# Padding the short value products of an attention stage to 128 rows, with their result columns contiguous

## What was changed

The tile of the new sample values gets 128 partitions instead of 8, and GpSimd zeroes it in each layer (and, once, the third block of the prompt values) before ScalarE copies the 8 (16) real rows in; ScalarE waits for that. The second matmul of each value product in C and D then runs over 128 rows. In D each sequence's 64 result columns become contiguous, and ScalarE's copy out of PSUM reads them in the other order.

```diff
-        vnew = at("vnew", [SS, SB, P], F32, I_)
+        vnew = at("vnew", [P, SB, P], F32, I_)
...
-            first = 2 * P if kind == "C" else TP + 16 * i
-            return qkx[:, 0:KD, first:first + 16], o[:, 0:P].rearrange("p (h s) -> p h s", h=KD)
+            if kind == "C":
+                return qkx[:, 0:KD, 2 * P:TP], o[:, 0:P].rearrange("p (h s) -> p h s", h=KD)
+            first = TP + 2 * SS * i
+            return (qkx[:, 0:KD, first:first + 2 * SS].rearrange("p h (b s) -> p h b s", b=2),
+                    o[:, 0:P].rearrange("p (b h s) -> p h b s", b=2, h=KD))
...
+                pool.wait_ge(pe_chunk, BASE[l] + N_U)
+                if l == 0:
+                    pool.memset(vp[:, 2, :], 0.0).then_inc(v_zero, 1)
+                pool.memset(vnew[:, :, :], 0.0).then_inc(v_zero, 1)
+
...
-                pool.dma_start(o_vs[l, WIN - SS:WIN], vnew[:, :, :]).then_inc(kv_out_done, 16)
+                pool.dma_start(o_vs[l, WIN - SS:WIN], vnew[0:SS, :, :]).then_inc(kv_out_done, 16)
...
                 act.wait_ge(vt_mm, l + 1)
+                act.wait_ge(v_zero, l + 2)
                 copy(vp[:, 0:2, :], ps[6][:, 0:256].rearrange("p (t n) -> p t n", t=2)).then_inc(v_ready, 1)
                 copy(vp[0:TP - 256, 2, :], ps[6][0:TP - 256, 256:384]).then_inc(v_ready, 1)
-                copy(vnew[:, 0:4, :], ps[5][0:SS, :].rearrange("p (b n) -> p b n", b=4)).then_inc(v_ready, 1)
-                copy(vnew[:, 4:8, :], ps[7][0:SS, :].rearrange("p (b n) -> p b n", b=4)).then_inc(v_ready, 1)
+                copy(vnew[0:SS, 0:4, :], ps[5][0:SS, :].rearrange("p (b n) -> p b n", b=4)).then_inc(v_ready, 1)
+                copy(vnew[0:SS, 4:8, :], ps[7][0:SS, :].rearrange("p (b n) -> p b n", b=4)).then_inc(v_ready, 1)
...
                         elif kind == "C":
-                            few = TP - 256
                             mm(ps[7][r, 0:128], vp[:, 1, r], pt[q][:, g, :], start=True, stop=False)
-                            ins = mm(ps[7][r, 0:128], vp[0:few, 2, r], pt[q][0:few, 2 + g, :], start=False, stop=True)
+                            ins = mm(ps[7][r, 0:128], vp[:, 2, r], pt[q][:, 2 + g, :], start=False, stop=True)
                         else:
                             for i in range(2):
                                 b = 2 * k + i
-                                out = ps[7][r, 0:128].rearrange("p (h i s) -> p h i s", i=2, s=SS)[:, :, i, :]
+                                out = ps[7][r, 64 * i:64 * i + 64]
                                 mm(out, vc[:, b, r], pt[q][:, i, r], start=True, stop=False)
-                                ins = mm(out, vnew[:, b, r], pt[q][0:SS, 2 + i, r], start=False, stop=True)
+                                ins = mm(out, vnew[:, b, r], pt[q][:, 2 + i, r], start=False, stop=True)
```

More of the change, by code:

```diff
@@ L256, in build_step @@
         qt_ready = sem("qt_ready")
-        k_ready, vt_mm, v_ready = sem("k_ready"), sem("vt_mm"), sem("v_ready")
+        k_ready, vt_mm, v_ready, v_zero = sem("k_ready"), sem("vt_mm"), sem("v_ready"), sem("v_zero")
         yr_ready, gates_ready = sem("yr_ready"), sem("gates_ready")
```

## The computation

```python
def cached_window_attention(q, k, v, cache_k, cache_v, sinks):
    b, s_new = q.shape[0], q.shape[1]
    kk = jnp.concatenate([cache_k.astype(k.dtype), k], axis=1)
    vv = jnp.concatenate([cache_v.astype(v.dtype), v], axis=1)
    ...
    s = jnp.einsum('bqkgd,bskd->bkgqs', qg, kk, preferred_element_type=jnp.float32) * ATT_SCALE
    p = sink_softmax(s, mask, sinks.reshape(N_KV_HEADS, GROUP).astype(jnp.float32))
    o = jnp.einsum('bkgqs,bskd->bqkgd', p.astype(vv.dtype), vv).reshape(b, s_new, ATT_W)
```

## The kernel as it stood

| what | value |
|---|---|
| time, median of 3 runs | 1448.24 us (1447.2 to 1449.54) |
| profiled execution: time, span | 1444.89 us, 1443.1 us |
| TensorE matmul busy | 1390.0 us (96%) |
| VectorE busy | 1086.1 us (75%) |
| ScalarE busy | 830.5 us (58%) |
| GpSimd busy | 157.9 us (11%) |
| chain that ended last | PE 79%, DVE 12%, issue 4%, ACT 3%, DMA 1% |
| mean granted TensorE clock | 0.992 of full |

### One profiled run, no edit

One profiled execution on the slowest core, in us unless ns is written; L12 is line 12 of the kernel. 1 busy time (PEld: TensorE's weight loads), 2 busy tenths in 40 slices (PEclk: granted clock), 3 DMA queues, 4 the chain that ended last, 5 costly groups with the idle time before them and its releaser, 6 DMA issues.

```text
span 1443.1 us, 24031 instructions
## 1 busy us (share of the span) xinstructions
PE 1390.0 (96%) x8252; PEld 1268.8 (88%) x8252; DVE 1086.1 (75%) x1597; ACT 830.5 (58%) x1224; POOL 157.9 (11%) x175
## 2 busy tenths in 40 slices
PE   6999999899999999999999998998999999999996
PEld 6988899899999999999888998986888888888884
DVE  5678776967666664465787669665999999989996
ACT  4355557734433333343555576255888888888883
POOL 2000002401000000001000025021120121021000
PEclk9999999999999999999999999998999999999998
DMA  6443335344544444444432444477999999999991
GB/s 236 132 138 92 94 116 150 118 147 141 176 139 142 144 145 143 140 140 146 124 100 88 130 133 125 145 289 260 384 397 386 403 373 372 400 377 374 388 327 53
DMA packets 83688, 299.86 MB, mean 208 GB/s; under 512 B 9616, under 2 KB 10896, under 8 KB 83600
## 3 DMA queue, kind: packets, MB, share of 16 engines
q1 hardware_dynamic: 78192, 279.96, 55.7%
q0 software_dynamic: 5408, 18.72, 4.2%
HBM read 287.07 MB, written 11.58 MB: 207 GB/s over the span
## 4 chain that ended last, share of the span: by engine, by line
PE 79%; DVE 12%; issue 4%; ACT 3%; DMA 1%; POOL 0%; DVEq 0%; ACTq 0%; POOLq 0%
PE ps L1392 17%; PE ps L1394 17%; PE ps L1393 17%; PE ps L1683 7%; PE ps L1687 7%; PE ps L1684 7%; DVE mwlo L945 3%; DVE wlo L880 3%; ACT whi L531 1%; PE ps L1491 1%; PE ps L1507 1%; DVE hs L1093 1%; ACT mwhi L531 1%; PE ps L1467 1%; PE ps L1516 1%
## 5 line engine op out<-in xcount | busy, mean ns | idle before, releaser
L880 DVE TENSOR_TENSOR wlo<-raw,whi 128x1024 fp32r<-128x1024 f32 x232 | 288.5, 1244 | 185.3 <-ACT whi L531 184.6
L531 ACT ACTIVATE whi<-raw 128x1024 fp32r<-128x1024 f32 x216 | 228.5, 1058 | 336.3 <-PE ps L1394 332.9
L945 DVE TENSOR_TENSOR mwlo<-mraw,mwhi 128x1024 fp32r<-128x1024 f32 x293 | 348.7, 1222 | 37.4 <-ACT mwhi L531 32.7
L531 ACT ACTIVATE mwhi<-mraw 128x1024 fp32r<-128x1024 f32 x293 | 307.3, 1060 | 62.1 <-PE ps L1687 61.6
L1392 PE MATMUL ps<-xuh,whi 128*128 128x336 f32 x576 | 184.6, 320 | 11.9 <-DVE xul L892 7.5
L1393 PE MATMUL ps<-xul,whi 128*128 128x336 f32 x576 | 182.7, 317 | 0.0
L1394 PE MATMUL ps<-xuh,wlo 128*128 128x336 f32 x576 | 182.5, 317 | 0.0
L1392 PE MATMUL ps<-xnh,whi 128*128 128x336 f32 x544 | 176.7, 325 | 4.8 <-DVE wlo L880 4.0
L1394 PE MATMUL ps<-xnh,wlo 128*128 128x336 f32 x544 | 172.4, 317 | 0.0
L1393 PE MATMUL ps<-xnl,whi 128*128 128x336 f32 x544 | 172.1, 316 | 0.0
L1683 PE MATMUL ps<-mwhi,xeh 128*128 128x512 f32 x384 | 153.2, 399 | 0.0
(11 more groups left out here) (308 smaller groups left out, 2672.9 us busy)
## 6 DMA issues: line engine op xcount, KB each, us to landing
mraw<-w_moe SPq DMA_DIRECT2D x295, 512.0 KB, 8.1
raw<-w_mix SPq DMA_DIRECT2D x160, 512.0 KB, 3.6
raw<-w_ffn SPq DMA_DIRECT2D x72, 512.0 KB, 3.6
x<-x_in SPq DMA_DIRECT2D x4, 336.0 KB, 5.0
tok_d<-xt POOLq DMA_DIRECT2D x6, 224.0 KB, 5.1
ysum_d<-zero POOLq DMA_DIRECT2D x3, 448.0 KB, 10.5
ysum<-ysum_d POOLq DMA_DIRECT2D x3, 448.0 KB, 10.0
o_y<-nt SPq DMA_DIRECT2D x8, 168.0 KB, 1.9
```

The lines of the kernel that those rows point to most:

```text
L531: return nc.scalar.activation(out, in_, ACT.Copy)
L880: v.tensor_tensor(wlo[c % SPLIT][:, :, :], raw[:, c % RING, :].rearrange("p (k n) -> p k n", n=P), f32(whi[c % SPLIT][:, :, :]), ALU.subtr ...
L945: v.tensor_tensor(mwlo[q % MRING][:, :, :], mraw[q % MRING][:, :].rearrange("p (k n) -> p k n", n=512), f32(mwhi[q % MSPLIT][:, :, :]), AL ...
```

## Expected

TensorE's chain through its value products was taken to set the pace; 1.7 us and 8.4 us saved sum to 10.1 us, of which 9.7 us was kept, giving 1438.5 us, range 1434.5 to 1443.0.

## Timing with the edit

Run time went down by 0.73%.

The changed kernel takes 1438.26 us (median; 1437.97 to 1439.67) against 1448.89 us for the kernel before on the same chip: a ratio of 0.9927 with a 95% interval of 0.9912 to 0.9943, that is 10.6 us less (8.3 to 12.8). The forecast was 1438.5 us.

What follows compares the result with a forecast made beforehand.

Steps and rivals of the forecast that it cites:

- C: Attention unit of the last prompt rows, 128 and 16 rows alternating: 1.44 to 0.60 us, 0.84 us saved, twice, 1.7 us.
- D: Sample unit, 16 records alternating 128 and 8 rows, 2.04 us: 1.05 us saved in each of 8 units, 8.4 us.
- the alternation of rows: In TensorE's value products, changing between 128 and few rows was read as the cost; removing it saves 10.1 us.
- the stride of the result columns: In the sample units' value products, spaced result columns; claimed not needed to explain the cost, no size given.
- one comparison in the trace of before: Two attention units with equal columns and 8 records: 1.44 us with 16 rows in every second pair, 0.60 us all over 128.
- The twin: Attention unit with 8 records all over 128 rows, 0.60 us; the last-prompt-rows unit was expected to cost the same.
- the sum of 10.1 us: Savings on TensorE's chain: 1.7 us from the last-prompt-rows units plus 8.4 us from the sample units.
- The discount: Behind the attention: most of 10.1 us should pass, VectorE having 3.40 us of idle time; 9.7 us kept.
- Zeroing: GpSimd's clearing of the value tile, claimed to come long before the values are needed; no size given.
- the reordered copy: ScalarE's copy of the sample units' results out of PSUM in the other order, claimed to have slack; no size given.

## Looking back

### Why the prediction was right

The main cause: in these traces TensorE does not run a matmul over 128 rows and one over 8, 16 or 64 rows into each other. In the kernel before, the value products of the sample units alternated between 128 and 8 rows, and each pair of records took 0.26 us. With all of them over 128 rows a pair takes 0.12 us, and pairs of the two halves of the heads also run side by side where they meet. That is 2.05 us to 0.90 us in each of 8 sample units and 1.44 us to 0.59 us in each of 2 units of the last prompt rows: 8 x 1.15 + 2 x 0.85 = 10.9 us on the chain, of which 10.6 us (8.3 to 12.8) show in the time, 1448.89 us to 1438.26 us.

Point by point:

- The prediction took the alternation of rows, and not the stride of the result columns, as the cost. Right, and separated on the chip: contiguous columns without padding ran at 0.9996 (0.9986 to 1.0007) of the time of before, padding with the old strided columns at 0.9929 (0.9913 to 0.9946), the full change at 0.9927.
- It read this from one comparison in the trace of before: the unit of the last prompt rows took 1.44 us for eight records while a unit with the same columns, all over 128 rows, took 0.60 us. It expected 0.84 us saved there; 0.85 us was. It put all of this down to the alternation. The twin's time also holds that its two halves of the heads run side by side: eight records of 128 columns take 0.59 us, where in turn, at the 0.11 us of a transpose of 128 columns, they would take 0.88 us. So at least 0.29 of the 0.85 us, and about 0.18 of the 1.15 us of a sample unit, come from this overlap, which the alternation had kept out (estimates from the start-to-start times; no run separates the two parts).
- For the sample units it had no twin with 64 columns and only bounds, 0.84 to 1.44 us saved, and took 1.05 us without saying why; 1.15 us was saved. This term was too small by 8 x 0.10 = 0.8 us.
- It discounted the sum of 10.1 us to 9.7 us for losses behind the attention. There were none in the trace: four sample units of layer 0 gain 4.60 us by their durations, and the first matmul of the attention projection, some 80 us later, comes 4.60 us earlier when counted from the first of these products. VectorE, next in line, keeps 2.25 us of its 3.40 us of idle time behind them. The discount and the too small term lie on the same side, so the saving was forecast 0.9 us too small (9.7 us, measured 10.6). That the forecast of 1438.5 us still lies within 0.3 us of the median is in part luck: the kernel before took 1448.89 us beside the changed one and not the 1448.24 us that the forecast started from.
- Zeroing was expected to be off the path, and the reordered copy to have slack. In layer 0 GpSimd zeroes at 63.60 and 63.74 us, and ScalarE begins to copy the values in at 80.84 us. The copy out of PSUM takes 0.25 us on ScalarE where it took 0.28 us, but not for its order: with the padding and the old order it takes 0.25 us too, and with the new order and no padding 0.28 us.

Timeline of GpSimd in the changed kernel (start us, busy us):

```profile
63.60 0.20 POOL L420 MEMSET vp<- 128x128 f32 x1 [7.26 <-PE ps L1403]
63.74 0.95 POOL L421 MEMSET vnew<- 128x1024 f32 x1
```

The strongest rival of the cause was that a product over few rows is slow in itself. With the short products padded to 64 rows only, so that 64 and 128 rows alternate, the pairs still took 0.26 us and the time stayed at 0.9994 (0.9984 to 1.0004) of before. With the short products left at 8 and 16 rows but ordered so that the rows change half as often, the kernel took 1439.89 us against 1447.98 us (0.9943, 0.9926 to 0.9960). A block over 8 rows took 0.26 us there, as did one over 128.

The Trainium skill, TensorEngine Tiling (Array Packing), section Key Properties, says that changing the tiling mode, and not just the tile, drains TensorE. The traces agree if the rows of a matmul are taken for its mode: rows of 8 and of 64 beside 128 both give pairs of 0.26 us, and 64-row products and 64-row scores start together. That the array drains is the Trainium skill's word; what the runs show is that the weight load and the first product of the next block come 0.15 us behind the last product of the block before (172.88 and 172.73 us in the kernel before), where in a run of equal rows the load is 0.05 us ahead of its product.

### What to carry to other kernels

Where short matmuls stand between full ones on a TensorE that sets the pace, look at the start-to-start times and not at the durations: 0.26 us for a pair of 64 columns beside 0.12 us is a stop at each change of rows. Give neighbours the same rows, by zero padding (a pair over 128 rows took no longer than one over 8) or, without any padding, by grouping products of equal rows; padding to 64 rows, short of the neighbour's 128, gave nothing that the time showed. Put products whose results go to different partitions next to each other, so that they run side by side. Whether padding and grouping together give more was not tried. The layout of the result columns made no difference here.

### What the runs showed of the hardware

- One stop is left at the head of each sample unit. In the changed kernel the first product starts at 172.91 us, 0.20 us behind the last transpose, where the transposes follow each other at 0.11 us, and the first pair takes 0.26 us where a later one takes 0.12 us:

```profile
172.71 0.27 PE L1500 MATMUL ps<-cst,sp 128*8 128x128 f32 x1
172.91 0.33 PE L1524 MATMUL ps<-pt,vc 128*64 128x64 f32 x2
```

  Both run over 128 rows, so here it is not the rows. The weights have 8 columns before and 64 after, and the one is a transpose and the other a product; no run separates these. In the 8 sample units the change leaves about 8 x 0.14 = 1.1 us this way (an estimate from the 0.26 and 0.12 us; no run tried to remove it).
- A block between two changes takes 0.26 us with two records of 64 columns and with four, when the four are for results on different partitions: ordering alone, with no zeroing and no larger tile, gained 8.1 us (5.8 to 10.7) where padding gained 9.6 us (7.8 to 12.6) in the same comparison.
